# Reordering pieces, scores and read-outs around the mixers of an HGRN2 / GLA decoder step

### Which function is being tuned?

```python
for l in range(DEPTH):
    mod = (cs @ w_ada[l] + b_ada[l])[:, None, :]
    sh1, sc1, g1, sh2, sc2, g2 = jnp.split(mod, 6, axis=-1)
    h = x * (1.0 + sc1) + sh1
    j = l // N_MIXERS
    if l % N_MIXERS == 0:
        y, s = hgrn2_mixer(h, hg_w_in[j], hg_lb[j], hg_norm_w[j], hg_w_out[j], s_hg[j])
    else:
        y, s = gla_mixer(h, gla_w_in[j], gla_w_gk2[j], gla_b_gk[j], gla_norm_w[j], gla_w_out[j], s_gla[j])
    x = layer_norm(ALPHA * x + (1.0 + g1) * y, ln_w[l, 0], ln_b[l, 0])
    h = x * (1.0 + sc2) + sh2
    y = jnp.square(jax.nn.relu(h @ w_up[l])) @ w_down[l]
    x = layer_norm(ALPHA * x + (1.0 + g2) * y, ln_w[l, 1], ln_b[l, 1])

def gated_linear_recurrence(q, k, v, log_f, s0):
    # S_t = diag(exp(log_f_t)) S_{t-1} + k_t v_t^T ; o_t = S_t^T q_t
    ...
```

### What does the change do?

1. Behind the second LayerNorm (`casts is LOW`, `splits is LOW`) ScalarE handles pieces 3 and 4, and VectorE shifts, scales and subtracts them, ahead of the casts and splits of the first three GLA tiles, which came between them before.
2. VectorE does the mixer's step ahead of the split in steps 10 and 11 of an HGRN2 iteration and in steps 11 and 12 of a GLA iteration; in these steps the scores of levels 0 and 1 are read.
3. GLA's read-out of the pair q = 2 is at step 4 and no longer at step 3, and the loads of the next head's first four states are issued at steps 5 to 8 and no longer at 4 to 7.

```diff
@@ TensorE, gl_step @@
-                if s in (1, 3, 5):
-                    gl_read_out(pn, (s + 1) // 2)
+                if s in (1, 4, 5):
+                    gl_read_out(pn, 1 if s == 1 else s - 2)
@@ ScalarE, layer_norm @@
             cast(casts, 0, 3)
             h_piece(i, e, 2)
+            if casts is LOW:
+
+                h_piece(i, e, 3)
+                h_piece(i, e, 4)
+                for g in range(4, 7):
+                    cast(LOW, 0, g)
+                return
             cast(casts, 0, 4)
             h_piece(i, e, 3)
             cast(casts, 0, 5)
-            if casts is not LOW:
-                cast(casts, 0, 6)
+            cast(casts, 0, 6)
             h_piece(i, e, 4)
-            if casts is LOW:
-                cast(casts, 0, 6)
@@ ScalarE, gl_step @@
                 if s <= 7:
                     gl_store(pn, s)
-                    if s < 4 or own:
-                        gl_load(*((pn, s + 4) if s < 4 else (n, s - 4)))
+                    if s < 4:
+                        gl_load(pn, s + 4)
+                if own and 5 <= s <= 8:
+                    gl_load(n, s - 5)
@@ VectorE, hg_iteration @@
             for s in range(16):
+                if s in (10, 11):
+                    hg_step(n, s, True, True)
+                    split(HG, n, s + AHEAD)
+                    continue
                 split(HG, n, s + AHEAD)
                 hg_step(n, s, True, True)
@@ VectorE, layer_norm @@
             split(splits, 0, 3)
             low(2)
             piece(3)
+            if splits is LOW:
+                shift(12, 16)
+                low(3)
+                piece(4)
+                low(4)
+                for g in range(4, 7):
+                    split(LOW, 0, g)
+                return
             split(splits, 0, 4)
             shift(12, 16)
             low(3)
             piece(4)
             split(splits, 0, 5)
-            if splits is not LOW:
-                split(splits, 0, 6)
+            split(splits, 0, 6)
             low(4)
-            if splits is LOW:
-                split(splits, 0, 6)
@@ VectorE, gl_iteration @@
             for s in range(24):
+                if s in (11, 12):
+                    gl_step(n, s, True, prev)
+                    split(GLA, n, s + AHEAD)
+                    continue
                 split(GLA, n, s + AHEAD)
                 gl_step(n, s, True, prev)
```

### What does the profiler show before the change?

How to read it: one execution, slowest core, us unless ns; L and a number is a source line. 1 busy time by engine, 2 the same in 40 slices (tenths; PEclk the granted TensorE clock), 3 DMA queues, 4 the chain that set the end, 5 groups by cost and what they waited for, 6 DMA issues and landing times.

```text
span 3182.1 us, 66481 instructions
## 1 busy us (share of the span) xinstructions
PE 3072.0 (97%) x26988; PEld 2866.9 (90%) x26988; DVE 1756.4 (55%) x2470; ACT 1304.4 (41%) x1701; POOL 304.3 (10%) x290
## 2 busy tenths in 40 slices
PE   6899999998999999999999899999999999999998
PEld 3688989887899999999999788987989999999998
DVE  2377777664644444444445666656474454444446
ACT  1355555542443333333333544444354343343433
POOL 0022221111300000000001311101130000000000
PEclk8899999999999999999999999999999999999999
DMA  9998777788687677676675765665445555555552
GB/s 340 317 307 258 256 247 253 252 274 275 214 275 251 196 243 232 213 252 212 227 257 179 245 222 151 213 225 192 139 134 166 166 166 166 166 166 166 166 166 77
DMA packets 541641, 685.67 MB, mean 215 GB/s; under 512 B 22225, under 2 KB 469257, under 8 KB 541065
## 3 DMA queue, kind: packets, MB, share of 16 engines
q1 hardware_dynamic: 484402, 625.43, 60.5%
q10 hardware_dynamic: 56960, 56.21, 5.3%
HBM read 650.88 MB, written 30.67 MB: 214 GB/s over the span
## 4 chain that ended last, share of the span: by engine, by line
PE 86%; DVE 5%; DMA 5%; ACT 2%; issue 2%; ACTq 0%; SPq 0%; DVEq 0%; POOL 0%; POOLq 0%
PE main L543 26%; PE main L545 25%; PE main L544 25%; PE bank L555 4%; DMA raw<-in_w_ada 2%; DMA gl_s<-in_state_gla 1%; PE bank L679 1%; DMA raw<-in_hg_w_out 1%; DVE w_lo L1817 1%; DMA raw<-in_hg_w_in 1%; ACT w_hi L1244 1%; DVE z L2298 0%; DVE z L2302 0%; DVE hg_s L2072 0%; PE bank L1122 0%
## 5 line engine op out<-in xcount | busy, mean ns | idle before, releaser
L1817 DVE TENSOR_TENSOR w_lo<-raw,w_hi 128x1024 fp32r<-128x1024 f32 x804 | 994.3, 1237 | 1213.8 <-ACT w_hi L1244 1210.1
L1244 ACT ACTIVATE w_hi<-raw 128x1024 fp32r<-128x1024 f32 x804 | 850.4, 1059 | 1562.4 <-PE main L545 1458.6
L543 PE MATMUL main<-a_hi,w_hi 128*128 128x288 f32 x4272 | 1297.5, 304 | 27.8 <-DVE a_lo L2332 16.3
L545 PE MATMUL main<-a_hi,w_lo 128*128 128x288 f32 x4272 | 1266.1, 296 | 0.0
L544 PE MATMUL main<-a_lo,w_hi 128*128 128x288 f32 x4272 | 1265.3, 296 | 0.0
L543 PEld LDWEIGHTS main<-a_hi,w_hi 128*128 128x128 f32 x4272 | 808.6, 189 | 70.2 <-issue 36.1
L544 PEld LDWEIGHTS main<-a_lo,w_hi 128*128 128x128 f32 x4272 | 808.4, 189 | 4.4 <-issue 1.7
L545 PEld LDWEIGHTS main<-a_hi,w_lo 128*128 128x128 f32 x4272 | 808.7, 189 | 0.0
L543 PE MATMUL main<-act_hi,w_hi 128*128 128x288 f32 x2048 | 606.3, 296 | 0.0
L545 PE MATMUL main<-act_hi,w_lo 128*128 128x288 f32 x2048 | 604.9, 295 | 0.0
L544 PE MATMUL main<-act_lo,w_hi 128*128 128x288 f32 x2048 | 601.9, 294 | 0.0
(11 more groups left out here) (317 smaller groups left out, 2017.6 us busy)
## 6 DMA issues: line engine op xcount, KB each, us to landing
raw<-in_w_ada SPq DMA_DIRECT2D x384, 512.0 KB, 6.5
raw<-in_w_up SPq DMA_DIRECT2D x256, 512.0 KB, 3.8
raw<-in_w_down SPq DMA_DIRECT2D x256, 512.0 KB, 3.4
raw<-in_hg_w_in SPq DMA_DIRECT2D x128, 512.0 KB, 6.5
raw<-in_gla_w_in SPq DMA_DIRECT2D x100, 512.0 KB, 3.8
raw<-in_hg_w_out SPq DMA_DIRECT2D x32, 512.0 KB, 4.8
gl_s<-in_state_gla ACTq DMA_DIRECT2D x32, 512.0 KB, 5.9
out_new_gla_sample<-gl_s ACTq DMA_DIRECT2D x32, 512.0 KB, 4.9
```

The source lines that it names most:

```text
L543: mm(out, hi, x_hi[:, kb, :], start=kb == 0, stop=False)
L545: last = mm(out, lo, x_hi[:, kb, :], start=False, stop=kb == KB - 1)
L1244: F(w_hi[:, st.split_slot(g)].rearrange("p k n -> p (k n)"), raw[:, slot, :], ACT.Copy).then_inc(hi_ready, 1)
L1817: V.tensor_tensor(w_lo[:, s].rearrange("p k n -> p (k n)"), raw[:, slot, :], w_hi[:, s].rearrange("p k n -> p (k n)").bitcast(F32), ALU.su ...
```

### How long did it take before?

| what | value |
|---|---|
| median of three runs | 3181.95 us (3180.92 to 3183.24) |
| the profiled execution's own time, and its span | 3183.87 us, 3182.1 us |
| TensorE matmuls busy | 3072.0 us, 97% |
| VectorE busy | 1756.4 us, 55% |
| ScalarE busy | 1304.4 us, 41% |
| GpSimd busy | 304.3 us, 10% |
| mean granted TensorE clock | 0.983 |
| HBM traffic | 214 GB/s over the span |
| share of TensorE in the chain that ended last | 86% |

### What was expected?

TensorE, busy for 97% of the span, was taken to bound the kernel, so only its waits could change. Terms: 4.1 + 3.2 + 1.8 + 2.5 - 1.6 = 10.0 us saved, so 3172 us, range 3165 to 3179 us.

### What happened to the run time?

New time over old: 0.9956, so close to no change.

The changed kernel takes 3169.73 us (median of six, 3168.87 to 3170.09). The kernel before, run beside it, takes 3182.68 us (median of six, 3180.92 to 3184.94). The ratio is 0.9956 with a 95% interval of 0.9944 to 0.9967, so the change makes the kernel 13 us (0.4%) faster.

What follows compares the result with a forecast made beforehand.

Steps and rivals of the forecast that it cites:

- Behind the LayerNorm: Behind the second LayerNorm: with the pieces ahead of the casts the fourth piece can start earlier, saving 4.1 us.
- the three casts and splits behind the last piece: Behind the second LayerNorm: moved behind the last piece while the low-rank product still runs, counted as no new wait.
- Level 0 ahead of the split, GLA: GLA iterations: reading level 0 before the 1.24 us split removes three TensorE waits, all 3.2 us counted.
- Level 0 ahead of the split, HGRN2: HGRN2 iterations: reading level 0 before the split shortens seven TensorE waits of 3.7 us in all, half counted, 1.8 us.
- The second read-out: GLA: the read-out one step later meets its state loads later; of 3.9 us of waits, 2.5 us counted as saved.
- The 1.6 us: No particular place in the kernel: 1.6 us taken back from the saving for waits that come up again elsewhere.
- The other side: Late splits and ring slots hold up weight tiles in ten iterations, 1.24 us each: about 3189 us; chance of slower 0.04.

### Why was the prediction right, and which terms were off?

The change was forecast to save 10.0 us (3172 us, range 3165 to 3179 us); the kernel took 3169.73 us against 3182.68 us, so 13.0 us were saved.

**The main cause.** TensorE bounds the kernel, and the change takes away waits of TensorE for work that stood behind something else in the queue of VectorE or ScalarE. Three parts carry the gain, each shown by putting it back alone: the order of split and mixer step in HGRN2 (525.2 us with the split first and 519.7 us with the step first, for seven iterations: 5.3 to 5.5 us), the order of pieces and casts behind the second LayerNorm (42.5 and 37.4 us: 5.1 us with the old order put back, 3.9 us between the kernel before and the changed one), and the same order of split and step in GLA (324.1 and 320.4 us, with a step of 1.1 us in each of three iterations: 3.4 us). The read-out and the loads may add 1 to 2 us, which is not clear of the scatter.

**Behind the LayerNorm: right.** The step was that ScalarE stands 6.24 us before a cast whose tile has not landed, while a finished piece waits behind it, and that the piece can start 4.1 us earlier. From the end of the LayerNorm's sums to the low-rank result it was 31.6 us before and 27.7 us after, 3.9 us less. The 42.5 us of the section held another 1.3 us that have nothing to do with the order: the last sums of the LayerNorm ran at a lower granted clock before. The two stretches, of before and of after (the stretch and its length, each engine's busy time and instructions, then the granted clock, 0.82 and 1.00, the DMA share and GB/s):

```profile
1743.00:1750.00 7.00, 5.09 (x36) 2.33 (x32) 4.71 (x13) 1.76 (x4) 0.00 (x0) 0.82 0.25 76
```
```profile
1737.00:1744.00 7.00, 5.09 (x58) 2.51 (x60) 5.64 (x16) 2.16 (x5) 0.00 (x0) 1.00 0.25 76
```

Between the last square and VectorE's first subtraction of the mean 4.0 us passed before and 2.7 us after. Another trace lost 0.9 us in the same sums, though only one cast and one split behind them had been moved; so they are no effect of the order. The order's worth is not fixed: most of it is what the tile's landing leaves standing. With the old order in the otherwise changed kernel, ScalarE stood 7.43 us, 1.2 us longer than in the kernel before, and the order was worth 5.1 us, 1.2 us more. That the three casts and splits behind the last piece make no new wait held too: GLA iteration 0 took 89.8 us before and after.

**Level 0 ahead of the split, GLA: right.** The step was that a split of 1.24 us covers each wait of 1.07 us, 3.2 us in all. All three waits went and the iterations became 3.4 us shorter.

**Level 0 ahead of the split, HGRN2: the step that missed in size.** Only half of the 3.7 us of waits was counted, 1.8 us, because VectorE might be held by the recurrence state and the scores rather than by the split. The wait fell with the split's place alone. VectorE from the end of step 9 to the read of step 10, in the iteration n = 2, with only the order of HGRN2 put back (split first, the second row):

```profile
297.33 0.75 DVE L1958 TENSOR_TENSOR hg_q<-hg_q,main 128x576 f32<-128x576 f32 x1
298.20 1.23 DVE L1823 TENSOR_TENSOR w_lo<-raw,w_hi 128x1024 fp32r<-128x1024 f32 x1
299.34 1.12 DVE L2078 SCALAR_TENSOR_TENSOR hg_s<-hg_s,hg_dec,bank 128x128 f32<-128x128 f32 x4
300.38 0.91 DVE L1967 TENSOR_TENSOR hg_x<-hg_x,hg_k 128x288 f32<-128x288 f32 x1
301.21 0.45 DVE L1967 TENSOR_TENSOR hg_x<-hg_x,hg_q 128x288 f32<-128x288 f32 x1
301.58 0.45 DVE L1983 COPY_PREDICATED hg_atts<-masks,bank 32x64 f32<-32x64 uint8 x2
302.05 0.30 DVE L1996 COPY_PREDICATED hg_near<-masks,bank 128x128 f32<-128x128 uint8 x1
```

No row has an idle time in brackets: from 297.33 us to the end of the read at 302.35 us VectorE works without a gap of more than 0.12 us, so what is taken out ahead of the read brings it forward. TensorE waits 0.55 us for this read, at 302.49 us. The same stretch in the changed kernel, with the step first:

```profile
293.53 0.75 DVE L1958 TENSOR_TENSOR hg_q<-hg_q,main 128x576 f32<-128x576 f32 x1
...
296.16 0.92 DVE L1967 TENSOR_TENSOR hg_x<-hg_x,hg_q 128x288 f32<-128x288 f32 x1
...
297.47 0.30 DVE L1996 COPY_PREDICATED hg_near<-masks,bank 128x128 f32<-128x128 uint8 x1
```

It takes 4.24 us and not 5.02 us. Of the split's 1.23 us 0.78 us are won, as the multiplication of the scores takes 0.92 us and not 0.45 us there; why is open. With the step first an iteration is 0.74 us shorter, more than the wait itself (0.60 us at the wait and 0.12 us at the next step), and the seven iterations 5.3 us. The term was too small by 3.5 us, which is more than the 3.0 us by which the forecast missed.

**The second read-out: not told apart from the scatter.** The step was that the read-out one step later meets its state loads later, which was counted at 2.5 us, and 1.6 us were taken back for waits that come up elsewhere. The wait for the state loads fell from 3.9 to 1.2 us between the two kernels; with read-out and loads put back alone it was 2.6 us, so only 1.4 us of it came back. GLA iterations 1 to 3 became 1.2 us longer by putting them back (321.7 us against a mean of 320.5 us); the kernel before (325.8 us) is 1.9 us above that mean once the 3.4 us of the scores are taken off. Traces with the same order differ by up to 1.7 us in these iterations, so the size stays open. The 1.6 us had no place of their own, and that 2.5 - 1.6 = 0.9 us lies near 1.2 us is in part luck.

**What looked like a cost and was none.** In the pair before and after, the first tiles of GLA's output projection became 2.1 us longer. The explanation that the read-out had filled a wait there, and no longer did, was tested and fell: with the read-out at its old place in the projection the stage took 54.8 us, as long as after (54.5 us). It was 51.7, 52.2 and 52.7 us in three other traces that have the new place. It is long where the granted clock falls to 1.2 GHz while TensorE has full tiles to do, 0.91 on average over 20 us, and short where the clock is 1.00 there. What decides where it falls stays open. The sections in which no part of the change shows an effect (the start to HGRN2 iteration 1, HGRN2's output projection with the first LayerNorm, the first 8 tiles of the first MLP and of GLA's output projection: -2.9, -0.7, +3.2, +2.1 us) add up to 1.6 us lost in this pair; such differences come up in them between the other traces as well, so that they are this small in sum is luck.

**The other side.** The late splits and the ring slots that they free late were forecast to cost up to a split in each of ten iterations. Nothing of that shows: no wait of TensorE for the low part of a weight tile stands in either list of waits.

### What carries over to other kernels?

An engine that looks idle for nearly half of the time (VectorE was busy for 55% of the span) can still be the late one at a single point of each iteration: look at its rows just before the wait, and if none of them has an idle time, every instruction there that is not needed yet is worth moving behind the one that is. Work that waits for a transfer belongs behind work that has its inputs, because an engine that stands in its queue for a landing holds all that follows; the gain is the standing less what the ready work still lacks. Line two traces up by the order of matmuls before explaining a section: a step in a section that was not edited, or that comes and goes between traces of the same order, is not to be put down to the change without a test.

### What did the runs show of the hardware?

Sections without any edit differed from trace to trace by up to 3.6 us (35.8 to 39.4 us for the first 8 tiles of the first MLP), though the rest of that MLP, 248 tiles behind it, took 850.2 us in all eight traces. In these first tiles the differences go with the waits for the loads of `in_w_ada` (2.5 us in the changed kernel, 1.2 us in the kernel before, 0.8 us in the shortest) and with TensorE's granted clock. A stretch of 7 us around most of those waits, in the changed kernel and in the kernel before (0.76 and 1.00 of the clock):

```profile
864.00:871.00 7.00, 5.65 (x43) 3.94 (x36) 1.23 (x1) 3.07 (x6) 0.00 (x0) 0.76 1.06 388
```
```profile
873.00:880.00 7.00, 6.40 (x52) 5.99 (x53) 1.86 (x2) 4.87 (x7) 1.77 (x3) 1.00 1.07 386
```

The clock does not fall at the same matmul in each run, and not only behind a wait. In the first tiles of GLA's output projection of the changed kernel it fell at 2207.9 us, where TensorE had had no wait longer than 0.2 us since 2201.6 us. TensorE was busy for all of these 5 us:

```profile
2207.00:2212.00 5.00, 5.00 (x27) 4.78 (x27) 1.61 (x3) 0.66 (x2) 0.00 (x0) 0.66 0.65 235
```

Behind the second LayerNorm it fell behind a wait of 2.87 us, and was back for the next chunk:

```profile
1757.02 0.40 PE L543 MATMUL main<-a_hi,w_hi 128*128 128x288 f32 x1 [2.87 <-DVE a_lo L2342]
...
1758.15 0.45 PE L545 MATMUL main<-a_hi,w_lo 128*128 128x288 f32 x1
1758.39 0.45 PE L543 MATMUL main<-a_hi,w_hi 128*128 128x288 f32 x1
...
1763.93 0.30 PE L544 MATMUL main<-a_lo,w_hi 128*128 128x288 f32 x1
1764.06 0.29 PE L545 MATMUL main<-a_hi,w_lo 128*128 128x288 f32 x1
```

The same matmul of 288 columns starts every 0.24 us in the one chunk and every 0.13 us in the other.

The Trainium skill, "TensorE: Matmul & The Clock Gate", section "Wait — 56ns, not 53.3ns?", says that matmuls start one behind the other at the number of columns over 1.2 GHz while the array is cold and over 2.4 GHz plus about 2.5 ns once it is warm; an estimate from that page for 288 columns is 0.240 and 0.1225 us. This trace agrees at the lower level with 0.24 us; at the higher one it shows 0.13 us, a little more than the estimate.
